# Query products in two column ranges, single weight tiles split ahead of joint blocks, and one tile for the third mixer's gates

**Profile.** One profiled execution on the slowest core, in us unless ns is written; L12 is line 12 of the kernel. 1 busy time (PEld: TensorE's weight loads), 2 busy tenths in 40 slices (PEclk: granted clock), 3 DMA queues, 4 the chain that ended last, 5 costly groups with the idle time before them and its releaser, 6 DMA issues. The chain is left out here.

```text
span 4087.7 us, 39367 instructions
## 1 busy us (share of the span) xinstructions
PE 3654.8 (89%) x14332; PEld 2417.0 (59%) x14332; DVE 2285.3 (56%) x4183; ACT 1486.0 (36%) x3058; POOL 1251.4 (31%) x844
## 2 busy tenths in 40 slices
PE   8889898999999999799687777777779998999999
PEld 6755586788778778443232232232247676678887
DVE  3664353666846373477777777777641763353161
ACT  1133244443232443134444444444441544333221
POOL 0012252454410014133333333333321222243443
PEclk9999999999999999899999999999999999999999
DMA  3211131224712222599999999999941211122222
GB/s 119 79 42 62 62 124 52 83 97 159 285 63 102 87 94 91 198 420 421 421 413 421 421 405 421 421 403 422 421 175 66 75 52 57 62 83 93 93 93 83
DMA packets 113965, 791.02 MB, mean 194 GB/s; under 512 B 13360, under 2 KB 13680, under 8 KB 22128
## 3 DMA queue, kind: packets, MB, share of 16 engines
q0 software_dynamic: 73728, 536.90, 31.7%
q1 hardware_dynamic: 40048, 251.63, 17.1%
HBM read 786.38 MB, written 2.10 MB: 193 GB/s over the span
## 5 line engine op out<-in xcount | busy, mean ns | idle before, releaser
L2912 PE MATMUL bank<-arena 128*128 128x512 f32 x1984 | 964.2, 613 | 266.9 <-ACT arena L2960 245.5
L2912 PEld LDWEIGHTS bank<-arena 128*128 128x128 f32 x1984 | 348.3, 191 | 849.3 <-issue 829.6
L977 PE MATMUL bank<-rounded,weights_hi 128*128 128x512 f32 (+1 forms) x2072 | 805.4, 389 | 35.1 <-DVE rounded L1073 16.0
L3007 DVE SCALAR_TENSOR_TENSOR arena<-arena,bank 128x1024 f32<-128x1024 f32 x512 | 624.7, 1221 | 342.5 <-DMA arena<-in_experts,arena 339.8
L920 POOL TENSOR_TENSOR weights_lo<-weight_ring,weights_hi 128x1024 fp32r<-128x1024 f32 (+3 forms) x221 | 517.5, 2342 | 944.1 <-ACT weights_hi L1003 943.9
L979 PE MATMUL bank<-rounded,weights_lo 128*128 128x512 f32 (+1 forms) x2072 | 799.7, 386 | 0.0
L978 PE MATMUL bank<-rounded,weights_hi 128*128 128x512 f32 (+1 forms) x2072 | 799.5, 386 | 0.0
L2993 POOL DMA_INDIRECT arena<-in_experts,arena x512 | 481.2, 940 | 877.3 <-PE bank L2912 706.5
L1003 ACT ACTIVATE weights_hi<-weight_ring 128x1024 fp32r<-128x1024 f32 (+3 forms) x273 | 273.0, 1000 | 735.7 <-PE bank L979 734.9
L977 PEld LDWEIGHTS bank<-rounded,weights_hi 128*128 128x128 f32 x2072 | 391.2, 189 | 122.2 <-issue 20.9
L979 PEld LDWEIGHTS bank<-rounded,weights_lo 128*128 128x128 f32 x2072 | 390.9, 189 | 78.9
(11 more groups left out here) (446 smaller groups left out, 4595.2 us busy)
## 6 DMA issues: line engine op xcount, KB each, us to landing
arena<-in_w_ada SPq DMA_DIRECT2D x48, 512.0 KB, 8.3
weight_ring<-in_w_up SPq DMA_DIRECT2D x22, 1024.0 KB
weight_ring<-in_w_down SPq DMA_DIRECT2D x8, 1408.0 KB
weight_ring<-in_w_ga SPq DMA_DIRECT2D x8, 1024.0 KB
weight_ring<-in_w_gb SPq DMA_DIRECT2D x8, 1024.0 KB
weight_ring<-in_w_q SPq DMA_DIRECT2D x8, 1024.0 KB
arena<-in_experts,arena POOLq DMA_INDIRECT x512
weight_ring<-in_w_mlp1a SPq DMA_DIRECT2D x8, 1024.0 KB
```

Of the source, the lines that this page charges most:

```text
L977: pe.matmul(out, hi[:, k - k0, :], x.hi(k), start=first, stop=False)
L2912: mm = pe.matmul(total[:, half * T:(half + 1) * T], diag[:, j, :], rows[:, j, D + half * T:D + (half + 1) * T], start=i % SLOTS == 0, stop ...
L3007: dve.scalar_tensor_tensor(row, row, 1.0, tokens(i // SLOTS), ALU.mult, ALU.mult, accum_out=dots[:, i:i + 1]).then_inc(s.dotted.sem, 1)
```

**Timings so far.**

- time, median of 3 (range): 4087.79 us (4086.32 to 4088.0)
- profiled execution: its time, its span: 4089.48 us, 4087.7 us
- granted TensorE clock, mean: 0.978
- TensorE busy: 3654.8 us (89%), 14332 matmuls
- VectorE, ScalarE, GpSimd busy: 2285.3, 1486.0, 1251.4 us
- indirect gather (queue q0): 536.90 MB, 31.7% of 16 engines' span
- DMA rate in slices 19 to 29 of 40 (102 us each): 402 to 422 GB/s
- VectorE waiting for a gathered row: 339.8 us (line 3007)
- TensorE idle before line 1990, released through its sequencer: 7.6 us, once
- the same before lines 977 and 1840: 7.2 and 3.0 us, once each

**Reference program.**

```python
# first block: mixer input
proj = x @ w_in
z, xbc, dt_raw, q, k, v, g = _split_cols(proj, IN_SIZES)
xbc = jax.nn.silu(_causal_dwconv(xbc, conv_w, conv_b))
...
# second block: mixture of experts; 8 heads, 16 experts each, for every token
q = n @ w_q                       # 8 heads x 2 halves x 128
s1, s2 = q_half1 @ sub_keys_1, q_half2 @ sub_keys_2
# the top 16 of each, the top 16 of their 256 sums, softmax: 16 experts a head
# y = sum over experts of gate * gelu(n . expert_u[e]) * expert_v[e]
...
# third block: mixer input
z = h @ w_in
(gu, gv, mq, mk, mv, mo, mi, mf, nq, nkc, nvc, nks, nvs, nkw, nvw, ngate, ga, gbr, gc) = jnp.split(z, ...)
y_a = gmlp_mixer(gu, gv, ...) @ w_up_a      # layer_norm(gelu(gv)), mixed along the tokens
y_b = mlstm_mixer(mq, mk, mv, mo, mi, mf, ...) @ w_up_b   # mi, mf: 4 columns each
y_c = nsa_mixer(nq, ..., ngate, ...) @ w_up_c             # ngate: 24 columns
```

**Change tried.** The queries of the first two heads are computed for tokens 0 to 127 first, scored, and only then for the other 384 tokens; the norm in front of them is scaled for the first 128 tokens and, on VectorE in the next block, for the rest. The keys are loaded during the layer before. A joint block has one weight tile split ahead, before its last evacuation, in place of two behind it, and at the end of the first mixer's input layer one is split for the block that follows. The silus of the first mixer's convolution go into four groups. The third mixer's gate columns form one split tile (turned by TensorE), with the keys' weights once and their copies made at evacuation. The gelu of `gv` moves to the next block.

```diff
@@ -166,14 +166,15 @@
     a["w3_mv"], a["w3_mo"] = slabs(w[:, o[4]:o[5]], 256), slabs(w[:, o[5]:o[6]], 256)
-    a["w3_mi"], a["w3_mf"] = slabs(w[:, o[6]:o[7]], 4), slabs(w[:, o[7]:o[8]], 4)
+    gates = np.zeros((D, P), np.float32)
+    gates[:, 0:4], gates[:, 32:36], gates[:, 64:88] = w[:, o[6]:o[7]], w[:, o[7]:o[8]], w[:, o[15]:o[16]]
+    a["w3_nif"] = slabs(gates, 128)
     a["w3_nq"] = slabs(w[:, o[8]:o[9]], 256)
...
 
-    a["w3_ksw"] = slabs(np.concatenate([k[:, g * 64:g * 64 + 64] for k in (ks, kw) for g in (0, 0, 1, 1)], 1), 256)
+    a["w3_ksw"] = slabs(np.concatenate([ks, kw], 1), 256)
     a["w3_vsw"] = slabs(np.concatenate([vs, vw], 1), 256)
-    a["w3_ng"] = slabs(w[:, o[15]:o[16]], 24)
     for n, name in enumerate(("ga", "gb", "gc")):
@@ -531,12 +531,12 @@
                 bank = lambda t: s.ps[(p.tile0 + t) % BANKS]
-                for t in tiles:
-                    pe.wait_ge(s.evac_done.sem, p.tile0 + t - BANKS + 1)
                 for c, (k0, k1) in enumerate(p.chunks):
...
                     for u, t in enumerate(tiles):
+                        if c == 0:
+                            pe.wait_ge(s.evac_done.sem, p.tile0 + t - BANKS + 1)
                         out, x = bank(t)[:, 0:p.width], p.split
@@ -706,7 +707,7 @@
     bank = lambda n: s.ps[n % 2]
-    next_high, next_low = split_ahead(s)
+    next_high, next_low = split_ahead(s, 1)
 
@@ -778,7 +779,10 @@
                     act.activation(fresh.hi(k), fresh.src(k), ACT.Copy).then_inc(s.act_hi.sem, 1)
-            high(1)
+                    if k == 4:
+                        high(1)
+            else:
+                high(1)
             next(other)
@@ -788,13 +792,14 @@
                     high(n + UNITS)
+                elif n + UNITS == count:
+                    act.wait_ge(s.units_done.sem, unit0 + n + 1)
+                    next_high(act)
                 take(n)
...
                 beside.act_end(act)
-            act.wait_ge(s.units_done.sem, unit0 + count)
-            next_high(act)
 
@@ -1219,12 +1224,15 @@
 
-    def scale(self, dve, t):
+    def scale(self, dve, t, tokens=T):
         if t == 0:
...
                 dve.wait_ge(self.centred.sem, self.centred.at(DT))
-        dve.scalar_tensor_tensor(self.dst[:, t, :], self.src[:, t, :], self.gain[:, t:t + 1], self.s.ps[6][:], ALU.mult, ALU.mult).then_inc(self.scaled.sem, 1)
+        dve.scalar_tensor_tensor(self.dst[:, t, 0:tokens], self.src[:, t, 0:tokens], self.gain[:, t:t + 1], self.s.ps[6][:, 0:tokens], ALU.mult, ALU.mult).then_inc(self.scaled.sem, 1)
+
+    def scale_others(self, dve, t, tokens, scaled):
+        dve.scalar_tensor_tensor(self.dst[:, t, tokens:T], self.src[:, t, tokens:T], self.gain[:, t:t + 1], self.s.ps[6][:, tokens:T], ALU.mult, ALU.mult).then_inc(scaled.sem, 1)
 
@@ -1357,7 +1366,7 @@
         for t in range(DT):
-            self.last.scale(dve, t)
+            self.last.scale(dve, t, self.tokens)
             if t and self.split:
@@ -1386,6 +1395,7 @@
         s = self.s
+        self.warm(pe, 3)
         pe.wait_ge(self.weighed.sem, self.weighed.at(3))
@@ -1456,26 +1466,24 @@
 
-def split_ahead(s):
-
-
+def split_ahead(s, count=UNITS):
 
...
     w = s.ring[:, slab % RING, 0:kt * width].rearrange("p (k n) -> p k n", k=kt)
-    tiles = [(u, k) for u in range(width // P) for k in range(0, kt, UNIT_K)][:UNITS]
+    tiles = [(u, k) for u in range(width // P) for k in range(0, kt, UNIT_K)][:count]
     raw = [w[:, k:min(k + UNIT_K, kt), u * P:(u + 1) * P] for u, k in tiles]
     place = lambda x, n: x[(units + n) % UNITS][:, 0:min(kt, UNIT_K) * P].rearrange("p (k n) -> p k n", n=P)
-    s.ahead = UNITS
+    s.ahead = count
 
...
         act.wait_ge(s.slab_ready[slab % RING], (slab // RING + 1) * 16)
-        for n in range(UNITS):
+        for n in range(count):
             act.activation(place(s.w_hi, n), raw[n], ACT.Copy).then_inc(s.hi_made.sem, 1)
...
     def low(pool):
-        for n in range(UNITS):
+        for n in range(count):
             pool.wait_ge(s.hi_made.sem, units + n + 1)
@@ -1555,12 +1563,22 @@
 
-    def store_v(act, step, t, ps):
-
-        if t < 12:
-            act.wait_ge(s.convolved.sem, s.convolved.at(t + 1))
-            act.activation(s.xs[:, t, :], s.xs[:, t, :], ACT.Silu, bias=s.col("ssd_conv_b")[:, t:t + 1])
-        return store_by_token(s.vt, TT)(act, step, t, ps)
+    nexts = []
+
+    def silu_beside(act, step, t):
+
+        for u in {0: range(8), 4: (8,), 8: (9,), 12: (10, 11)}.get(t, ()):
+            act.wait_ge(s.convolved.sem, s.convolved.at(u + 1))
+            act.activation(s.xs[:, u, :], s.xs[:, u, :], ACT.Silu, bias=s.col("ssd_conv_b")[:, u:u + 1])
+        if t == 12:
+            nexts.extend(split_ahead(s, 1))
+            act.wait_ge(s.units_done.sem, s.units - 1)
+            act.wait_ge(s.hi_made.sem, s.split_units)
+            nexts[0](act)
+
+    def next_low(pool):
+        pool.wait_ge(s.lo_made.sem, s.split_units)
+        nexts[1](pool)
 
@@ -1599,8 +1617,8 @@
         part("w_qk", x, store(lambda t: s.qk[:, t, :]), side=first_convs, side_steps=12, side_after="w_xbc"),
-        part("w_v", x, store_v, tokens=TT, pe_before=partners, side=rotate),
-    ], sync_last=load_rope)
+        part("w_v", x, store_by_token(s.vt, TT), tokens=TT, pe_before=partners, side=rotate, evac_before=silu_beside),
+    ], sync_last=load_rope, pool_end=next_low)
     s.loaded.passed(16)
@@ -2010,7 +2028,8 @@
             yield
-        yield
+        for _ in range(3):
+            yield
         for h in range(heads):
@@ -2062,7 +2082,7 @@
     linears_beside(s, [part("w_mixu", Split(lambda k: s.u[:, k, :], 8, s.rounded(58), s.rounded(66)), store(lambda t: waiting[:, t, :]))],
-                   Beside(18, 0.95, on_pe, on_act, on_dve, load_memory))
+                   Beside(20, 0.95, on_pe, on_act, on_dve, load_memory))
     for c, n in ((mean_ready, 8), (cen_ready, 8), (sq_ready, 8), (var_ready, 8), (std_ready, 2), (spread, 8), (applied, 8), (high_ready, 8)):
@@ -2384,14 +2404,17 @@
     norm_mix = RowNorm(s, s.x, s.n, False, 1, s.col("norm_mix"), None, None, (tile(73), tile(72)), by_rows=True)
+    behind_down = Seam(s, "w_down", ln3, norm_mix)
+    s.norm_ffn = RowNorm(s, s.x, s.n, False, 1, s.col("norm_ffn"), None, None, (tile(63), tile(64)))
+    output_begun = s.tiles + 5 * DT + 1
     linears_in_a_row(s, [
...
              evac_before=modulate_before, act_at={2: silu_row}, made_by=lambda k: (min(2 * k + 2, 2 * FF_TILES - 1), gated_ready, gated_ready.at(k + 1))),
-        part("w2_ax", s.n_split, store(lambda t: s.ax[:, t, :]), seam=Seam(s, "w_down", ln3, norm_mix), more_room=room_for_weights(s, 40), after=modulate_last),
-    ] + second_mixer(s, s.act_tiles + 2 * FF_TILES + DT, s.tiles + 2 * DT, s.convolved.at(2 * FF_TILES)), dve_end=gains,
-        ending=Seam(s, "w2_o", RowNorm(s, s.x, s.n, False, 1, s.col("norm_ffn"), None, None, (tile(63), tile(64)))))
+        part("w2_ax", s.n_split, store(lambda t: s.ax[:, t, :]), seam=behind_down, more_room=room_for_weights(s, 40), after=modulate_last),
+    ] + second_mixer(s, s.act_tiles + 2 * FF_TILES + DT, s.tiles + 2 * DT, s.convolved.at(2 * FF_TILES), gains), sync_end=lambda sync: load_keys(s, sync, output_begun),
+        ending=Seam(s, "w2_o", s.norm_ffn, tokens=P))
     s.convolved.passed(RT)
@@ -2551,6 +2575,8 @@
             conv_r(dve, step, RT - 1)
+        if t == 1:
+            gains(dve)
 
@@ -2858,8 +2887,6 @@
         def _(sync):
-            sync.dma_start(keys.rearrange("p c n -> p (c n)"), s.I["keys"]).then_inc(s.loaded.sem, 16)
-            sync.dma_start(choice.iota, s.I["iota"]).then_inc(s.iota_loaded.sem, 16)
             for j in range(slabs):
@@ -2869,16 +2896,35 @@
         def _(pe):
+            def weights(t, k):
+                w = s.ring[:, (first + t // 2) % RING, 0:kt * width].rearrange("p (k n) -> p k n", k=kt)
+                return w[:, k, t % 2 * P:(t % 2 + 1) * P]
+
+            def wait_for_weights(t):
+                if t % 2 == 0:
+                    slab = first + t // 2
+                    pe.wait_ge(s.slab_ready[slab % RING], (slab // RING + 1) * 16)
+
+            def first_products(t):
+                wait_for_weights(t)
+                if t >= 2:
+                    pe.wait_ge(first_taken.sem, first_taken.at(t - 1))
+                for k in range(DT):
+                    mm = pe.matmul(s.ps[t % 2][:, 0:P], weights(t, k), n[:, k, 0:P], start=k == 0, stop=k == DT - 1)
+                mm.then_inc(first_made.sem, 1)
+
...
                     t, k = divmod(m, DT)
-                    slab = first + t // 2
+                    begin = first_columns(t)
                     if k == 0:
-                        pe.wait_ge(s.evac_done.sem, tile0 + t - 1)
-                        if t % 2 == 0:
-                            pe.wait_ge(s.slab_ready[slab % RING], (slab // RING + 1) * 16)
-                    w = s.ring[:, slab % RING, 0:kt * width].rearrange("p (k n) -> p k n", k=kt)
```

(121 more changed lines are left out.)

**Outcome.** New time over old: 0.9753, so faster.

The changed kernel takes 3987.26 us (median of 4, 3986.24 to 3988.43), the kernel before 4087.89 us beside it: 100.6 us less, ratio 0.9753 (0.9736 to 0.977). The forecast was 4026 us, 4006 to 4052: the direction was right, the gain was 62 us in the forecast and is 100.6 us.

The account below looks back on a forecast made before the run. TensorE was taken to bound the first and third blocks, the gathers most of the second. Gains of 19, 26, 14 and 5 us sum to 64, taken as 62: 4026 us, range 4006 to 4052.

Parts of the forecast that it names:

- First choice: First expert choice before the gathers: starts 21 us earlier with 128 of 512 columns, about 2 us shared bandwidth; gain 19 us.
- The third mixer's gates and keys: Third projection: 22 us from gate products, 11 us from keys, against 5.5 us new tile and 1 us turns; gain 26 us.
- Block starts: Joint block starts: 9.9 us wait behind gelu falls to about 3, waits of 7.6, 7.2, 3.0 us may halve; gain 14 us.
- Silus: TensorE's 11.4 us of waits for ScalarE's evacuations: the grouped silus may return 5 us.
- The danger that was named: Joint blocks wait for their second tile and full row buffers cancel the gathers' gain: about 4095 us; slower given 0.02.

**Why the forecast had the direction and too small a gain.**

The measured gain is 100.6 us, against 62 us forecast. It lies in TensorE's time outside the gathers (the indirect transfers of the experts' rows), which fell from 2784.8 to 2684.7 us while the gathers kept their 1302 us. Of those 100 us, 37 us are idle time, about 26 us come from less work at the lower granted clock (an estimate, half of the 51 us by which TensorE's busy time at that clock fell), and 37 us are work removed or moved into the gathers.

The step that failed is the price of TensorE's waits. The forecast counted about half of the waits at block starts (14 us) and in front of evacuations (5 us), 19 us in all, at one pace, and had no term for the clock behind a wait. The waits went nearly whole, from 38.4 to 10.4 us at the block starts and from 11.4 to 0.6 us in front of evacuations. With the old block starts put back the kernel took 4009.6 us, 22.3 us more than the changed kernel, and with the silus put back in front of the evacuations, and the wait for all four banks, 3998.37 us, 11.1 us more. These 33.4 us are 14.4 us over the two terms, the largest share that the runs account for of the 38.6 us that the forecast lacked. The others are 7.1 us in the third mixer's products, 1.1 us in the first choice, 2 us that were taken off a sum of 64, and 14 us that no part undone alone accounts for; where those came from stays open. Against the kernel before as it was timed beside each of these kernels, each part is 2 to 3 us smaller and that rest 24 us.

That the clock is part of the price is shown in one layer. In the kernel before, TensorE waited 2.2 us in the first input layer; shortly behind it the granted clock fell from its upper level (2.4 GHz) to its lower one (1.2 GHz) and the starts of the next 256-column products stood 0.21 us apart in place of 0.12 us. With that layer's waits put back it took 191.0 us; with the same waits filled with products that nobody reads, 185.1 us, and the kernel 3990.16 in place of 3998.37 us. At the block starts it is not shown as firmly: with the old starts put back the kernel took 4009.6 us (4004.68 to 4012.9), and with fillers at the block ends 4004.11 us (4001.07 to 4006.29), less than the 8 to 12 us that I expected, and the ranges overlap. So the 26 us are an estimate, and they can't be set whole against the 38.6 us: part of that clock was in the products that the forecast did price.

Point by point:

- First choice, forecast 19 us: the choice was to start 21 us earlier, less 2 us for query weights that share the gathers' bandwidth. (By its own terms, scalings from 1648.86 us on, 2 and 6 us, it is 22 us.) The mechanism was right: from the norm's first scaling to the choice's first step 7.5 us were measured against 30.2 us before, and with this part undone the first gather came 23.7 us later. The 2 us didn't show: the gathers were 1.0 us shorter. Undoing it cost 20.1 us; that this is so near to 19 is partly luck, for that kernel was 3.7 us shorter behind the gathers, where the change does nothing.
- The third mixer's gates and keys, forecast 26 us: undoing them cost 33.1 us. The three plain gate products were taken as 22 us "by starts" where the trace has 26.2 us busy; from the first start to the last end they take 26.1 us before and 26.0 us with the part undone. And a wait for split weights in front of that half of the projection, 5.1 us before and 5.0 us with the part undone, is 1.7 us in the changed kernel; it had no term. These two, 4.0 and 3.3 us, are as much as was missing. In the other direction, the four turns cost 3.1 us, 2.7 us of it waiting, where the forecast had 1 us. About 10 us of the plain products stood at the lower clock; what that cost by itself no run separates.
- Block starts, forecast 14 us with the gelu (by its own terms, 6.9 us and half of 17.8 us, it is 15.8 us): mis-sized. I took half of three waits and left out the 5.2 and 5.5 us in front of the first and behind the last joint block. They fell from 38.4 us (5.2 + 3.0 + 7.6 + 7.2 + 9.9 + 5.5) to 10.4 us (1.7 + 1.1 + 1.9 + 2.2 + 1.1 + 2.4). Undoing the split alone cost 22.3 us. Part was given back: behind three of the earlier starts TensorE waits 4.4, 3.8 and 1.5 us for VectorE, where it waits 0.96 us behind the first and not at all behind the others with the old starts.
- Silus, forecast 5 us of the 11.4 us of waits: all but 0.6 us went. Undoing them cost 11.1 us in all and 15.4 us in their layer, of which 9.2 us were idle time.
- The danger that was named, one split tile too few or row buffers that fill while TensorE makes the other queries, didn't come: behind each start no wait for the second tile stands in the trace, and the gathers' length didn't change.

The reordered steps of the first block's last joint block had no term in the forecast, and no run isolated them; nor did one isolate the gelu's move or the three products added to a norm.

**What to carry to other kernels.**

A wait of TensorE in a dense stretch is priced with what the clock does behind it: look at the granted clock of the windows behind the largest waits before summing, and count busy time at the lower level as about half recoverable (with the three waits of one layer filled, 5.9 us came back of 11.3 us at that level). Where a stage's length is fixed by transfers, as the gathers here, everything that isn't needed for its first transfer belongs behind its start. A wait that ends at a block's barrier may go nearly whole, not by half, when all that the barrier waits for can be made beside the last products; then look for the engine that is late next (here VectorE, for up to 4.4 us behind a start). A time taken from product records is read from the first start to the last end before it is made smaller: 26 us of plain products were forecast as 22.

**What the hardware showed that was not expected.**

In one block start of the kernel with the old starts, TensorE did nothing from 388.6 to 396.1 us. The granted clock was 1.00 up to 393.9 us, 0.50 from 394.1 us on, and still 0.50 in the first 4.5 us of the next products. It rose again after they had run without a gap. In the first input layer of the kernel before, the fall came only 1.1 us after the products had begun again, at 159.4 us, behind an idle time of 2.2 us. Not every wait of this size is followed by a fall. At the start of the layers behind the first block TensorE waits 2.18 us in the changed kernel and in those with one part undone that leave this start alone. Behind it (the products begin at 468.2 and 467.3 us) the clock stayed at 1.00 in the changed kernel, the first line, and fell to 0.50 with the first choice put back, the second, though that edit acts a thousand us later (it fell there with the silus or the gates put back, too):

```profile
469.10:472.50 3.40, 3.40 (x17) 1.00 0.01 2
...
468.40:471.40 3.00, 3.00 (x9) 0.50 0.01 3
```

So the clock's share in a gain varies from kernel to kernel with nothing in the edit to tell it.

The Trainium skill, "TensorE: Matmul & The Clock Gate", section "Wait — 56ns, not 53.3ns?", gives back-to-back matmuls N / 1.2 GHz apart at the lower clock and N / 2.4 GHz + 2.5 ns at the upper. An estimate from it for 256 columns is 0.213 and 0.109 us; the trace has 0.21 and 0.12 us, in agreement at the lower clock and 0.01 us more at the upper. The same page of the Trainium skill, section "What's actually happening", calls the penalty of the ramp, the first matmuls at the lower clock, below 1% of a typical kernel span. That agrees with the start of this kernel, where the first 13 products of 512 columns start 0.43 to 0.56 us apart and the later ones 0.23 us, some 3 us lost in 4087.7 us; the profile shows the granted clock as 1.00 there, so the sums at half clock leave them out. The falls behind waits are not in that figure: half of the 104.6 us at the lower clock outside the gathers, an estimate of 52 us, is 1.3% of the span.
